# A 31-tap causal convolution as nine block matrices over four token phases, in a decoder block on eight cores

### What does this kernel compute?

```python
n   = rmsnorm(h, g_mix)
a_h, a_b, a_c, glu_v, glu_g, gate_a, gate_b = split(n @ w_in)     # 1024 x5, 2048 x2 columns
y_a = (a_b * causal_depthwise_conv(a_c * a_h, conv_a_w)) @ w_out_a  # 3 taps
u   = (glu_v + bv) * sigmoid(glu_g + bg)
v   = causal_depthwise_conv(u, conf_dw_w) + conf_dw_b             # 31 taps, 1024 channels
v   = silu(layernorm(v, conf_ln_g, conf_ln_b))
y_b = v @ w_pw_b + b_pw_b
h   = h + (sigmoid(gate_a) * y_a + sigmoid(gate_b) * y_b) @ w_o
h   = h + swiglu(rmsnorm(h))                                      # D 2048, DFF 5632
h   = h + sigmoid(rmsnorm(h) @ w_ple_gate) * (p @ w_ple_proj)
out = rmsnorm(h)

def causal_depthwise_conv(u, w):   # out[t] = sum_k w[k] * u[t - (K-1) + k]
```

### What does the change do?

Tokens are kept in four phases throughout: token 4i + s lies at place i of phase s, and the host orders the input, the per-layer input and the output so. For the 31-tap convolution, a tile of u (128 channels, all phases) is stored to DRAM and loaded back as four groups of 32 channels, with the four phases of these 32 channels on the 128 partitions. One 128x128 block matrix then covers up to four taps for four phases, and nine of them, each with 256 places, make the convolution of a group: 36 matmuls of 256 columns for a block of 128 channels in place of 62 of 512. GpSimd makes the block matrices from a new table of taps (590 KB, loaded after the last n1). The output is biased, summed, normalized and put through SiLU in the new layout, stored to DRAM and loaded back with channels on partitions. The order at the start changes too: all n1 go ahead of the raw gates and values on VectorE, and conv_b(2) moves behind the projections of block 4. The reload of the input for the residual reads runs of 1 KB in place of 4 KB.

```diff
 NRAW = 3
 
+NPH = 4
+TP = T // NPH
+TPE = TE // NPH
+HP = HALO // NPH
+ND = 9
+NG = 4 * NJ
+
 TT3 = [(i * 352, 352) for i in range(3)]
-TA3 = [(i * 342, 342) for i in range(3)]
-AOFF = HALO - 2
+TA3 = [(0, 86), (86, 86), (172, 85)]
 
 
 def _kc(w):
...
+def _prep_taps(conf_dw_w):
+
+
+    taps = np.zeros((NPH, 32, NG, ND, NPH), np.float32)
+    w = conf_dw_w.reshape(31, NG, 32)
+    for s in range(NPH):
+        for d in range(ND):
+            for r in range(NPH):
+                k = 30 - r + s - 4 * d
+                if 0 <= k <= 30:
+                    taps[s, :, :, d, r] = w[k].T
+    return taps.reshape(128, NTAP)
...
+Z_AT = [[], [], [0], [1], [2, 3], [4, 5], [6, 7], []]
...
+    taps_d = nc.dram_tensor("taps", [128, NTAP], F32, kind="ExternalInput").ap()
+    du_d = nc.dram_tensor("du", [NJ, 128, TE], BF16, kind="Internal").ap()
+    dv_d = nc.dram_tensor("dv", [NJ, 128, T], BF16, kind="Internal").ap()
...
         def conv_b(j):
             pe.wait_ge(pool_done, POOL["dg", j])
-            pe.wait_ge(dve_done, DVE["um", j] if j < NRAW else DVE["u", j, 2])
-            for tt in range(2):
-                base = HALO + tt * 512 - 30
-                free_bank("cv", j, tt)
-                group(ps("cv", j, tt)[:, :], 31, lambda k: dg_[j % 2][:, k, :],
-                      lambda k: ub_[j % 3][:, base + k:base + k + 512]).then_inc(pe_done, PE.now("cv", j, tt))
+            pe.wait_ge(u4_in[j % 3], 64 * (j // 3 + 1))
+            for half in range(2):
+                free_bank("cv", j, half)
+                for q in (2 * half, 2 * half + 1):
+                    r = group(ps("cv", j, half)[:, (q % 2) * TP:(q % 2 + 1) * TP], ND, lambda d: dg_[j % 2][:, q, d, :],
+                              lambda d: u4_[j % 3][:, q * TPE + HP - d:q * TPE + HP - d + TP])
+                r.then_inc(pe_done, PE.now("cv", j, half))
 
         def conv_a(j):
+
+
             pe.wait_ge(pool_done, POOL["d3", j])
             pe.wait_ge(dve_done, DVE["ca", j, 2])
+            ca, d3 = ca_[j % 2], d3_[j % 2]
             for tt in range(2):
                 free_bank("c3", j, tt)
-                group(ps("c3", j, tt)[:, :], 3, lambda k: d3_[j % 2][:, k, :],
-                      lambda k: ca_[j % 2][:, tt * 512 + k:tt * 512 + k + 512]).then_inc(pe_done, PE.now("c3", j, tt))
+                out = ps("c3", j, tt)[:, :].rearrange("p (s t) -> p s t", s=2)
+                pe.matmul(out, lhsT=d3[:, 2, :], rhs=ca[:, 2 * tt:2 * tt + 2, 1:TP + 1], start=True, stop=False)
+                if tt == 0:
+                    pe.matmul(out[:, 0, :], lhsT=d3[:, 1, :], rhs=ca[:, 3, 0:TP], start=False, stop=False)
+                    pe.matmul(out[:, 1, :], lhsT=d3[:, 1, :], rhs=ca[:, 0, 1:TP + 1], start=False, stop=False)
+                    r = pe.matmul(out, lhsT=d3[:, 0, :], rhs=ca[:, 2:4, 0:TP], start=False, stop=True)
+                else:
+                    pe.matmul(out, lhsT=d3[:, 1, :], rhs=ca[:, 1:3, 1:TP + 1], start=False, stop=False)
+                    r = pe.matmul(out, lhsT=d3[:, 0, :], rhs=ca[:, 0:2, 1:TP + 1], start=False, stop=True)
+                r.then_inc(pe_done, PE.now("c3", j, tt))
...
                 in_proj_b(g, 3, i, nT)
-        for j in range(3):
-            conv_b(j)
+        conv_b(0)
+        conv_b(1)
         for j in range(4, NJ):
             wait_ring(f"B{j // 2}")
             for g in ("gg", "gv"):
                 for i in range(3):
                     in_proj_b(g, j, i, nT)
+            if j == 4:
+                conv_b(2)
             conv_b(j - 1)
 
         for j in range(NJ):
...
-                    group(ps(g, j, i)[:, 0:n], KC, lambda k: w[:, k, :],
-                          lambda k: nT[:, k, AOFF + c0:AOFF + c0 + n]).then_inc(pe_done, PE.now(g, j, i))
+                    group(ps(g, j, i)[:, 0:NPH * n], KC, lambda k: w[:, k, :],
+                          lambda k: nT4[:, k, :, HP - 1 + c0:HP - 1 + c0 + n]).then_inc(pe_done, PE.now(g, j, i))
             if j == 0:
                 conv_b(NJ - 1)
             if j == 1:
...
-                    src = (sumv, sumq)[k // 2][:, (k % 2) * 512:(k % 2 + 1) * 512]
+                for k, src in enumerate((sumv, sumq)):
                     free_bank("lnst", k)
-                    pe.matmul(ps("lnst", k)[:, :], lhsT=ones32, rhs=src, start=True,
-                              stop=True).then_inc(pe_done, PE.now("lnst", k))
+                    group(ps("lnst", k)[:, 0:TP], 4, lambda q: onesb,
+                          lambda q: src[:, q * TP:(q + 1) * TP]).then_inc(pe_done, PE.now("lnst", k))
             w = w_a("ab", j)
             wait_ring(piece_of(("ab", j)))
             for tt in range(2):
                 free_bank("ab", j, tt)
...
                 group(ps("ya", c, tt)[:, :], 8, lambda k: woa[:, k, :],
                       lambda k: yaT[:, k, ts_]).then_inc(pe_done, PE.now("ya", c, tt))
                 if c == 0 and tt == 0:
-                    pe.wait_ge(act_done, ACT["silu", NJ - 1])
+                    pe.wait_ge(vt_in, 64 * NJ)
...
         def conv_out(j):
-            for tt in range(2):
-                act.wait_ge(pe_done, PE["cv", j, tt])
-                act.activation(out=vpre[:, j, tt * 512:(tt + 1) * 512], in_=ps("cv", j, tt)[:, :], func=AF.Identity,
-                               bias=prm[:, P_DWB + j:P_DWB + j + 1]).then_inc(act_done, ACT.now("vp", j, tt))
-            act.wait_ge(act_done, ACT["vp", j, 1])
+            for q in range(4):
+                act.wait_ge(pe_done, PE["cv", j, q // 2])
+                act.activation(out=vpre[:, j, q * TP:(q + 1) * TP], in_=ps("cv", j, q // 2)[:, (q % 2) * TP:(q % 2 + 1) * TP],
+                               func=AF.Identity, bias=prm[:, P_DWB + 4 * j + q:P_DWB + 4 * j + q + 1]).then_inc(act_done, ACT.now("vp", j, q))
+            act.wait_ge(act_done, ACT["vp", j, 3])
             if j >= 2:
                 act.wait_ge(dve_done, DVE["sq", j - 1])
             act.activation(out=sumq if j == 0 else vsq, in_=vpre[:, j, :], func=AF.Square).then_inc(act_done, ACT.now("vsq", j))
...
     def silu_v(act, j):
         act.wait_ge(dve_done, DVE["z", j])
-        act.activation(out=vT[:, j, :], in_=z_[j % 2], func=AF.Silu, bias=prm[:, P_LNB + j:P_LNB + j + 1],
-                       scale=prm[:, P_LNG + j:P_LNG + j + 1]).then_inc(act_done, ACT.now("silu", j))
+        if j >= 2:
+            act.wait_ge(dv_out, 16 * (j - 1))
+        for q in range(4):
+            g = 4 * j + q
+            act.activation(out=vb_[j % 2][:, q * TP:(q + 1) * TP], in_=z_[j % 2][:, q * TP:(q + 1) * TP], func=AF.Silu,
+                           bias=prm[:, P_LNB + g:P_LNB + g + 1],
+                           scale=prm[:, P_LNG + g:P_LNG + g + 1]).then_inc(act_done, ACT.now("silu", j, q))
 
     def vector_program(dve):
         def unscale(k, j, raw, evicted):
             dve.wait_ge(act_done, evicted)
...
+        def raw_u(j):
+            unscale("gr", j, rawg_[j], ACT["rg", j, 2])
+            unscale("vr", j, rawv_[j], ACT["rv", j, 2])
 
...
+        def mask_halo(j, made):
+            halo = ub_[j % 3].rearrange("p (s t) -> p s t", s=NPH)[:, :, 0:HP]
+            dve.wait_ge(dve_done, made)
+            dve.tensor_tensor(out=halo, in0=halo, in1=hmask, op=ALU.mult).then_inc(dve_done, DVE.now("um", j))
...
         def u_in(j):
             ub = ub_[j % 3]
-            dve.wait_ge(pe_done, PE["cv", j - 3, 1])
+            dve.wait_ge(du_out, 16 * (j - 2))
             for i, (c0, n) in enumerate(TT3):
                 dve.wait_ge(pe_done, PE["gv", j, i])
                 dve.wait_ge(act_done, ACT["sig", j, i])
                 dve.scalar_tensor_tensor(out=ub[:, c0:c0 + n], in0=ps("gv", j, i)[:, 0:n], scalar=prm[:, P_BV + j:P_BV + j + 1],
                                          in1=sg_[j % 2][:, c0:c0 + n], op0=ALU.add, op1=ALU.mult).then_inc(dve_done, DVE.now("u", j, i))
-                if i == 0:
-                    dve.wait_ge(dve_done, DVE["u", j, 0])
-                    dve.tensor_tensor(out=ub[:, 0:HALO], in0=ub[:, 0:HALO], in1=hmask, op=ALU.mult).then_inc(dve_done, DVE.now("um", j))
+            mask_halo(j, DVE["u", j, 2])
 
...
                 dve.tensor_tensor(out=acc1, in0=acc1, in1=sqx_[kc % 2], op=ALU.add).then_inc(dve_done, DVE.now("acc", kc))
         dve.wait_ge(act_done, ACT["exp1",])
-        unscale("gr", 0, rawg_[0], ACT["rg", 0, 2])
-        unscale("vr", 0, rawv_[0], ACT["rv", 0, 2])
-        norm1(0)
-        norm1(1)
+        for kc in range(KC):
+            norm1(kc)
+        raw_u(0)
+        raw_u(1)
         u_raw(0)
-        for kc in range(2, KC):
-            norm1(kc)
-        for j in (1, 2):
-            unscale("gr", j, rawg_[j], ACT["rg", j, 2])
-            unscale("vr", j, rawv_[j], ACT["rv", j, 2])
-            u_raw(j)
-        sums(0)
+        raw_u(2)
+        u_raw(1)
+        u_raw(2)
         u_in(3)
         sums(1)
-        sums(2)
         for j in range(4, NJ):
             u_in(j)
+            if j == 4:
+                sums(2)
```

(168 more changed lines are left out.)

110 lines of the change are left out of this document (60 added, 50 removed).

### What does the profiler show before the change?

The page is one execution under the profiler, slowest core; times in us unless marked ns, Lnnn a source line. Parts: engine busy times, 40 slices in busy tenths (PEclk is TensorE's granted clock), DMA queues, the critical chain, the costliest instruction groups (busy, mean ns, idle before and its releaser), DMA issues.

```text
span 1996.2 us, 23351 instructions; the slowest of 8 cores (1989.2 to 1996.2 us)
## 1 busy us (share of the span) xinstructions
PE 1911.7 (96%) x9210; PEld 905.8 (45%) x9210; DVE 667.5 (33%) x841; ACT 290.0 (15%) x443; POOL 289.9 (15%) x228
## 2 busy tenths in 40 slices
PE   4899999999999999996999999999999999998995
PEld 1545555554444444442444444444444444443442
DVE  5753312112111111142324143241432414334666
ACT  3221112112111111211000000000000000013432
POOL 0242301121111111340000000000000000025432
PEclk8899999999999999998999999999999999999997
DMA  9452114223434347428325164261642615434213
GB/s 235 80 100 46 25 33 85 54 43 72 87 64 87 72 85 154 131 43 137 69 59 105 36 113 73 54 110 32 112 75 53 114 33 107 81 68 85 43 43 127
DMA packets 20122, 160.84 MB, mean 81 GB/s; under 512 B 2352, under 2 KB 2480, under 8 KB 11312
## 3 DMA queue, kind: packets, MB, share of 16 engines
q0 software_dynamic: 10512, 133.70, 37.0%
q1 hardware_dynamic: 9504, 25.65, 3.8%
HBM read 284.64 MB, written 8.39 MB: 147 GB/s over the span
## 4 chain that ended last, share of the span: by engine, by line
PE 93%; DVE 2%; DMA 2%; issue 1%; SPq 1%; ACT 0%; DVEq 0%; POOLq 0%; POOL 0%; ACTq 0%
PE bank L636 93%; DMA big<-x_fm 1%; DMA big<-wflat 1%; DVE big L1069 1%; DVE big L1032 1%; SPq L1314 1%; PE bank L665 0%; DVE big L1184 0%; PE bank L722 0%; DVE big L1087 0%; PE bank L684 0%; DVE big L1212 0%; DVE big L1167 0%; DVE big L1026 0%; POOLq L1328 0%
## 5 line engine op out<-in xcount | busy, mean ns | idle before, releaser
L636 PE MATMUL bank<-big 128*128 128x512 bf16 (+2 forms) x9088 | 1877.5, 370 | 35.5 <-DVE big L1069 16.0
L636 PEld LDWEIGHTS bank<-big 128*128 128x128 bf16 x9088 | 890.7, 98 | 1023.2 <-issue 55.8
L1184 DVE TENSOR_TENSOR big<-big,bank 128x512 f32<-128x512 f32 x352 | 240.6, 687 | 60.2 <-PE bank L636 58.7
L1167 DVE TENSOR_TENSOR big<-bank,big 128x512 bf16<-128x512 f32 x88 | 60.9, 692 | 560.6 <-PE bank L636 552.3
L1225 POOL DMA_DIRECT2D big<-wflat x66 | 36.3, 550 | 1024.5 <-PE bank L636 1000.9
L988 ACT ACTIVATE big<-bank 128x512 f32<-128x512 f32 x88 | 52.5, 597 | 808.1 <-PE bank L636 801.8
L1245 POOL TENSOR_TENSOR big<-big 128x512 f32<-128x512 f32 x90 | 124.5, 1383 | 178.1 <-ACT big L883 173.5
L1141 DVE TENSOR_TENSOR big<-bank,big 128x512 f32<-128x512 f32 x32 | 22.1, 692 | 247.2 <-PE bank L636 243.7
L1069 DVE SCALAR_TENSOR_TENSOR big<-big 128x512 bf16<-128x512 f32 (+1 forms) x96 | 85.4, 937 | 7.4 <-ACT big L890 7.4
L1289 POOL TENSOR_TENSOR big<-big 128x512 bf16<-128x512 f32 x32 | 40.4, 1263 | 280.7 <-DVE big L1144 280.7
L883 ACT ACTIVATE big<-big 128x512 f32<-128x512 f32 x96 | 60.4, 629 | 135.4 <-DVE big L1153 88.7
(11 more groups left out here) (61 smaller groups left out, 314.4 us busy)
## 6 DMA issues: line engine op xcount, KB each, us to landing
big<-wflat POOLq DMA_DIRECT2D x50, 2048.0 KB, 16.5
big<-wflat POOLq DMA_DIRECT2D x16, 1536.0 KB, 12.3
big<-x_fm SPq DMA_DIRECT2D x16, 528.0 KB, 20.7
big<-x_fm SPq DMA_DIRECT2D x16, 512.0 KB, 24.7
out<-big SPq DMA_DIRECT2D x32, 256.0 KB, 2.7
big<-wflat POOLq DMA_DIRECT2D x2, 1024.0 KB, 16.9
big<-wflat POOLq DMA_DIRECT2D x4, 256.0 KB, 12.2
big<-p_fm POOLq DMA_DIRECT2D x1, 512.0 KB, 42.5
```

Of the source, the lines that this page charges most:

```text
L636: r = pe.matmul(out, lhsT=lhs(k), rhs=rhs(k), start=(k == 0), stop=(k == n - 1))
L1167: dve.tensor_tensor(out=f3[:, cc, tt * 512:(tt + 1) * 512], in0=ps("fu", b, cc, tt)[:, :], in1=sl_[it % 2], op=ALU.mult).then_inc(dve_done ...
L1184: dve.tensor_tensor(out=h[:, c, ts_], in0=h[:, c, ts_], in1=ps("fd", b, c, tt)[:, :], op=ALU.add).then_inc(dve_done, DVE.now("hd", b, c, tt))
```

### How fast was the old version?

| | |
|---|---|
| time, median of three runs | 1998.09 us (1996.57 to 2376.89) |
| profiled execution: time, span of the slowest core | 1997.74 us, 1996.2 us |
| spans of the eight cores | 1989.2 to 1996.2 us |
| TensorE matmul busy | 1911.7 us, 96% of the span, 9,210 matmuls |
| VectorE, ScalarE, GpSimd busy | 667.5, 290.0, 289.9 us |
| mean granted TensorE clock | 0.982 of full speed |
| chain that ended last | PE 93%, DVE 2%, DMA 2%, issue 1%, SPq 1% |
| TensorE waited for VectorE or DMA, longest totals | L674 for L1081 26.5 us; L636 for L1069 16.0, for wflat 9.3, for L1032 8.0 |
| DMA in all | 160.84 MB in 20,122 packets, mean 81 GB/s |

### Did it help?

Change in run time: -2.1%.

| | before | after |
|---|---|---|
| time, median | 1997.33 us | 1954.70 us (1953.96 to 1955.17) |
| ratio to before, 95% interval | | 0.9787 (0.9774 to 0.9799) |
| profiled execution: time, span of the slowest core | 1997.74, 1996.2 us | 1954.71, 1953.1 us |
| spans of the eight cores | 1989.2 to 1996.2 us | 1940.9 to 1953.1 us |
| TensorE matmul busy | 1911.7 us | 1835.2 us |

The comparison leaves out executions in which a whole die ran at a lower clock; of the four of before one is such, 2376.89 us, and without it the median is 1996.57 us. The kernel is about 42 us faster (42.6 between the medians in the table); 63 us were forecast, and the time lies in the range. The slowest core is one of four that end at 1951.6 to 1953.1 us, with 36.7 to 37.8 us of waits for u; the other four end at 1940.9 to 1942.8 us, with 32.2 to 33.9 us.

The account below looks back on a forecast made before the run. TensorE was taken to bound the kernel where the change acts. From 1998 us, 76 us of matmuls and 8 us of waiting at the start came off and 20 us came back: 1934 us, predicted as 1935, range 1915 to 1958 us.

Parts of the forecast that it names:

- The arithmetic: Convolution on TensorE: 16 groups of diagonal matmuls removed, 107 us, and 288 matmuls of 256 columns added, 31 us; net 76 us.
- the way to a slower kernel: Weight loads not hidden behind 256 columns, start stalled 40 us, input reload 10 us late: 1992 us; within 2% had chance 0.09.
- The new order at the start: At the start, with all n1 first, TensorE's wait for the last n1 goes: about 8 us gained.
- What comes back: Between gg, gv of block 3 and conv_b(2): conv_b(0) 5 us late, conv_b(1) 12 more, clock 3; 20 us lost.
- The delayed VectorE: At the start, u stands while GpSimd makes block matrices (7.52 us for 1.32 before), counted within the 20 us back.
- Later blocks were forecast to have slack enough: Later blocks: 14 us of projections between u and its convolution, said to be enough for both DRAM transfers.
- The reload of the input in 1 KB runs: Reload of the input for the residual: 10 us late, counted only in the 1992 us case.

### Why was the prediction right in direction and 20 us too low?

The main cause of the measured outcome: the 31-tap convolution costs TensorE 31.5 us in place of 107.1, which with the new order at the start won 86 us; of these about 43 went into three waits for the tile u to come back from DRAM, 37.0 us, and the low clock behind them, 6.1 us. With the way of u through DRAM left out the kernel took 1920.3 us in place of 1954.7. The waits are long because transfers of u run beside the loads of weights: with those loads held back until tiles of u had returned, and the first block matrices after u, the complete kernel took 1931.9 us, with 4.6 us of waits for u and 10.6 us for the block matrices.

- *The arithmetic* was forecast as 107 us removed and 31 added. By the traces it is 107.1 and 31.5: 496 matmuls of 512 columns at 216 ns, and 18 of 256 columns every 1.97 us at full clock. Weight loads hid, so the way to a slower kernel that hung on them (206 ns a matmul) did not come.
- *The new order at the start* was forecast to be worth 8 us. Alone in the kernel before it was worth about 6 us: TensorE's wait of 8.0 us and the low clock of that stretch (2.6 us) went, and a wait of 2.6 us for the tile u with 1.6 us lost to a low clock came. In the changed kernel that second part is inside the wait for u.
- *What comes back* was forecast at 20 us, made of the convolution of block 0 (conv_b(0)) 5 us late, conv_b(1) 12 us more and 3 us of clock. This is the step that failed. conv_b(0) was 30.3 us late and conv_b(1) not at all, as everything it needed arrived in the meantime. I had seen the engines 0.99 busy with ring loads but gave two transfers only a few microseconds; the store of 264 KB took 18.9 us, before the reload had begun. With two of the weight loads put off, the same store, issued at the same time, took 2.0 us. The clock took 6.1 us in place of 3.
- *The delayed VectorE* was forecast as part of that. It is real, 15.4 us for an operation of 1.3 us, and cost nothing as long as the transfers behind it were slow: with GpSimd's constructions begun later, u was ready 13 us earlier and the kernel took 1955.1 us. Holding back two early weight loads alone gave 1962.2 us and both edits together 1953.9 us, 8.3 us less, so there the delay did count. In both, the wait went over to the tile of block 1 or 2, wherever the held-back loads then met a transfer.
- *Later blocks were forecast to have slack enough* with 14 us of projections. Two of them had not: blocks 5 and 7 made TensorE wait 4.1 and 2.6 us. The store of block 7 took 16.1 us, issued 0.6 us after a ring load; the mask of block 5 took 7.0 us beside a construction on GpSimd.
- *The reload of the input in 1 KB runs* was no loss: VectorE waited 8.9 us for it where it had waited 9.8.

The sum closes to about 1 us: 75.6 us of matmuls, 8.0 of wait and 2.6 of clock at the start, less 37.0 of waits and 6.1 of low clock behind them (5.3 us at 0.50, twice 4.1 us at 0.58), makes 43.1; measured 42.6. It is taken from one execution of each kernel, whose other terms differ by a microsecond or two (TensorE could have begun gg of block 3 at 80.9 us before and began it at 79.3 after). In the forecast's terms: 76 + 8 - 20 = 64, and the 20 should have been about 40.

### What carries over to other kernels?

Price a small transfer on the critical path by what else is in the DMA engines when it is issued, not by its size: 264 KB took 2.0 us alone, 12.7 us behind one 2 MB load, 18.9 and 20.7 us behind two, and 39.8 us behind two with a third joining them. Holding back one or two such loads moved the wait to the next small transfer; only an order of nearly all the loads against the transfers of the stage brought it down, from 37.0 to 4.6 us. And a delay that stands first in the chain of waits can be worth nothing to remove when a slower one lies behind it.

### What did the runs show of the hardware?

- **Two DMA queues share the engines far from evenly in time.** The store needed 3.6% of the engines' time and yet took 18.9 us beside the weight loads; its 144 packets were moved over 14.5 us, and with the engines free in 0.8 us (99.2 to 100.0 us, two weight loads put off). The same held for the reload, four loads of 66 KB: 7.8 to 18.0 us each beside a weight load, with u ready earlier, and about 2 to 4 us each where none ran.
- **A VectorE operation with two SBUF inputs can stand for as long as GpSimd works on SBUF.** 15.36 us beside two constructions of block matrices, 13.12 us beside two of diagonal matrices, 1.3 us beside none, while operations with an input from PSUM kept their 0.58 us. The Trainium skill, SBUF — State Buffer, section "SBUF: two separate sides", calls the port pair of the two engines an exclusive lock, held for the whole instruction. By that rule the operation should have had a chance between the two constructions; the trace shows it finishing only behind the second. Elsewhere in the same trace VectorE did get that turn: a sum begun at 136.8 us ended at 139.9, 1.1 us behind the first of two constructions, and the second took 8.9 us in place of 7.9. No run here says why the two cases differ.
- **TensorE mostly comes back from a wait at half clock, and the loss does not follow the wait's length.** Behind waits of 30.3 us (the changed kernel), 4.8 us (the way through DRAM left out) and 2.6 us (the new order alone in the kernel before) the granted clock was 0.50 (1.2 GHz) in the first 5.3, 6.0 and 3.2 us, which cost 2.6, 3.0 and 1.6 us. Another core of the last run had the same wait of 2.6 us and stayed at 1.00, and so did a core of the changed kernel behind waits of 2.0 and 1.1 us.
